# Opening of the attention pass reordered, and a load at a pass boundary cut into three parts

## The edit

In pass M's opening: the weights wML and wMK are issued when x tile 1 has landed instead of tile 0, and wQ and wKV after the third tile's statistics; the two memsets of GpSimd come first; block 1's x tiles 0 and 1 are issued before the wait for wMK. Block 1's statistics come behind block 0's roots, four before block 0's projections end, its norms and transposes are spread among block 0's N and V units, and block 2's first two tiles are normed and transposed (by DMA) ahead of block 1's projections. Block 2's other two tiles are placed at steps 2.6 and 3.6 instead of 2.5 and 5.0. The table of angles is copied by one broadcast DMA instead of eight, and the stores of the turned queries move from SyncE's queue to GpSimd's. Block 1's N units are copied by VectorE instead of ScalarE.

At the end of pass G: the last block's pairs 28 to 30 are made one behind the other on GpSimd; quarters 0 to 7 of `hu_first` are loaded when pair 29 is done, 12 to 15 next, and 8 to 11 last, behind the store of `ua`; the first merge's gate waits for the first load alone, its branch product for the other two. G's windows of the last block are set out over two turns, and the last `finish` comes behind the first later product.

```diff
@@ -108,25 +108,26 @@
         def pass_M(wreg, g_early):
             STAGE_A = [("T", t) for t in range(4)] + [("L", c) for c in range(3)] + [("K", 0), ("S", 0), ("K", 1), ("R", 0), ("S", 1)]
             STAGE_B = ([("X", 0), ("X", 1)] + [("N", i) for i in range(4)] + [("Q", i) for i in range(4)] + [("V", t) for t in range(4)])
-            OPEN = ([(0, ("stats", t)) for t in range(4)]
-                    + [(0, u) for u in (("norm", 0), ("norm", 1), ("T", 0), ("norm", 2), ("T", 1), ("norm", 3), ("T", 2), ("T", 3),
-                                        ("angles", 0), ("angles", 1), ("L", 0), ("L", 1), ("square", 0), ("L", 2), ("square", 1), ("K", 0), ("square", 2),
-                                        ("S", 0), ("square", 3), ("K", 1), ("root", 0), ("square", 4), ("scale", 0), ("R", 0), ("S", 1), ("root", 1),
-                                        ("turn_k", 0))]
-                    + [(1, ("stats", 0)), (1, ("stats", 1)), (0, ("X", 0)), (0, ("X", 1)), (0, ("scale", 1)), (1, ("norm", 0)), (1, ("norm", 1)),
-                       (0, ("turn_q", 0)), (1, ("angles", 0))]
-                    + [(0, ("Q", i)) for i in range(4)] + [(0, ("odd_q", 0)), (2, ("load", 0)), (2, ("load", 1)), (1, ("stats", 2)), (1, ("stats", 3))]
-                    + [(0, ("N", i)) for i in range(4)] + [(0, ("odd_k", 0)), (1, ("norm", 2)), (1, ("norm", 3)), (1, ("T", 0)), (1, ("T", 1)),
-                       (0, ("home_q", 0)), (0, ("store", 0)), (0, ("V", 0)), (0, ("V", 1)), (1, ("T", 2)), (1, ("T", 3)), (0, ("V", 2)), (0, ("V", 3)), (0, ("home_k", 0))]
-                    + [(1, ("L", 0)), (1, ("L", 1)), (1, ("square", 0)), (2, ("stats", 0)), (1, ("L", 2)), (1, ("square", 1)), (2, ("stats", 1)),
-                       (2, ("norm", 0)), (2, ("load", 2)), (1, ("K", 0)), (1, ("square", 2)), (1, ("S", 0)), (2, ("norm", 1)), (2, ("load", 3)), (1, ("square", 3)),
-                       (1, ("K", 1)), (1, ("root", 0)), (1, ("square", 4)), (1, ("scale", 0)), (1, ("R", 0)), (1, ("S", 1)), (1, ("root", 1)),
-                       (1, ("turn_k", 0)), (1, ("scale", 1)), (2, ("T", 0)), (2, ("T", 1)), (1, ("store", 0))])
-            SPAN = [(1, STAGE_B, 0.0, 9.0), (2, STAGE_A[4:], 11.0, 27.0), (2, STAGE_B, 29.0, 43.0), (3, STAGE_A[4:], 30.0, 60.0), (3, STAGE_B, 64.0, 88.0),
-                    (4, STAGE_A[4:], 64.0, 100.0), (4, STAGE_B, 104.0, 128.0), (5, STAGE_A[4:], 104.0, 134.0), (5, STAGE_B[:2], 146.0, 156.0),
-                    (6, STAGE_A[4:8] + STAGE_A[9:10], 138.0, 158.0), (5, STAGE_B[2:], 160.0, 174.0), (6, STAGE_A[8:9] + STAGE_A[10:], 176.0, 183.0), (6, STAGE_B, 186.0, 203.0),
+            OPEN = ([(0, ("stats", i)) for i in range(4)]
+                    + [(0, u) for u in (("norm", 0), ("norm", 1), ("T", 0), ("norm", 2), ("T", 1), ("norm", 3), ("T", 2), ("T", 3))]
+                    + [(2, ("load", 0)), (2, ("load", 1))]
+                    + [(0, u) for u in (("angles", 0), ("angles", 1), ("L", 0), ("L", 1), ("square", 0), ("L", 2), ("square", 1), ("K", 0), ("square", 2),
+                                        ("S", 0))]
+                    + [(0, u) for u in (("square", 3), ("K", 1), ("root", 0), ("square", 4), ("scale", 0), ("R", 0), ("S", 1), ("root", 1))]
+                    + [(1, ("stats", 0)), (1, ("stats", 1)), (0, ("X", 0)), (0, ("X", 1)), (0, ("turn_q", 0)), (1, ("stats", 2)), (1, ("stats", 3)), (0, ("turn_k", 0)), (0, ("scale", 1))]
+                    + [(1, ("norm", 0)), (1, ("norm", 1))] + [(0, ("Q", i)) for i in range(4)] + [(0, ("odd_q", 0)), (1, ("angles", 0))]
+                    + [(0, ("N", i)) for i in range(4)] + [(0, ("odd_k", 0)), (0, ("home_q", 0)), (1, ("T", 0)), (1, ("norm", 2)), (0, ("V", 0)), (0, ("V", 1)),
+                       (1, ("T", 1)), (1, ("norm", 3)), (0, ("V", 2)), (0, ("V", 3)), (0, ("home_k", 0)), (1, ("T", 2)), (1, ("T", 3)),
+                       (0, ("store", 0)), (2, ("stats", 0)), (2, ("stats", 1)), (2, ("norm", 0)), (2, ("load", 2)), (2, ("norm", 1)), (2, ("load", 3)), (2, ("T", 0)), (2, ("T", 1))]
+                    + [(1, u) for u in (("L", 0), ("L", 1), ("square", 0), ("L", 2), ("square", 1), ("K", 0), ("square", 2), ("S", 0), ("square", 3), ("K", 1),
+                                        ("root", 0), ("square", 4), ("scale", 0), ("R", 0), ("S", 1), ("root", 1), ("turn_k", 0), ("scale", 1))]
+                    + [(1, ("store", 0))])
+            STAGE_Q = STAGE_B[:2] + STAGE_B[6:10] + STAGE_B[2:6] + STAGE_B[10:]
+            SPAN = [(1, STAGE_B, 0.0, 9.0), (2, STAGE_A[4:], 10.5, 27.0), (2, STAGE_B, 31.0, 43.0), (3, STAGE_A[4:], 30.0, 60.0), (3, STAGE_B, 64.0, 88.0),
+                    (4, STAGE_A[4:], 64.0, 100.0), (4, STAGE_B, 104.0, 128.0), (5, STAGE_A[4:], 104.0, 134.0), (5, STAGE_Q[:2], 146.0, 156.0),
+                    (6, STAGE_A[4:8] + STAGE_A[9:10], 138.0, 158.0), (5, STAGE_Q[2:], 160.0, 174.0), (6, STAGE_A[8:9] + STAGE_A[10:], 176.0, 183.0), (6, STAGE_B, 186.0, 203.0),
                     (7, STAGE_A[4:], 186.0, 222.0), (7, STAGE_B, 226.0, 246.0)]
-            NORMS = {2: (-2.5, 5.0), 3: (14.0, 28.0), 4: (46.0, 60.0), 5: (74.0, 93.0), 6: (106.0, 126.0), 7: (156.0, 176.0)}
+            NORMS = {2: (0.0, 0.0, 2.6, 3.6), 3: (14.0, 28.0), 4: (46.0, 60.0), 5: (74.0, 93.0), 6: (106.0, 126.0), 7: (156.0, 176.0)}
             SHARE = {"T": 1.0, "L": 1.8, "K": 1.8, "S": 1.0, "R": 2.0, "X": 1.4, "N": 0.8, "Q": 0.8, "V": 0.8}
             PIECES = {"T": 8, "L": 8, "K": 8, "S": 3, "R": 8, "X": 3, "N": 2, "V": 2, "Q": 3}
 
@@ -144,17 +145,17 @@
                     if b < 7:
                         when[b + 1, ("angles", 0)] = x1 + 1.5
                     when[b, ("odd_k", 0)] = n3 + 1.2
-                    when[b, ("home_k", 0)] = n3 + 5.2
+                    when[b, ("home_k", 0)] = n3 + (2.5 if b == 1 else 5.2)
                     when[b, ("odd_q", 0)] = q3 + 1.2
                     when[b, ("home_q", 0)] = q3 + 1.3
-                for b, (lo, hi) in NORMS.items():
+                for b, ends in NORMS.items():
                     for t in range(4):
-                        at = lo + (hi - lo) * t / 3
-                        if b > 2 or t >= 2:
-                            when[b, ("stats", t)] = at - 1.9
-                            when[b, ("norm", t)] = at
-                        if b > 2 or t >= 2:
-                            when[b, ("T", t)] = at + 0.7
+                        at = ends[t] if len(ends) == 4 else ends[0] + (ends[1] - ends[0]) * t / 3
+                        if b == 2 and t < 2:
+                            continue
+                        when[b, ("stats", t)] = at - 1.9
+                        when[b, ("norm", t)] = at
+                        when[b, ("T", t)] = at + 0.7
                 for b in range(2, 8):
                     for t in range(4):
                         if b > 2:
@@ -163,8 +164,8 @@
                         when[b, ("square", k)] = when[b, ("L", k) if k < 3 else ("K", k - 3)] + 0.8
                     for c in range(2):
                         when[b, ("root", c)] = when[b, ("S", c)] + 0.7
-                        when[b, ("scale", c)] = when[b, ("S", c)] + 2.2
-                    when[b, ("turn_k", 0)] = when[b, ("R", 0)] + 1.8
+                        when[b, ("scale", c)] = when[b, ("S", c)] + (0.9 if b == 1 else 2.2)
+                    when[b, ("turn_k", 0)] = when[b, ("R", 0)] + (0.9 if b == 1 else 1.8)
                     when[b, ("store", 0)] = when[b, ("L", 2)]
                 return when
 
@@ -173,7 +174,7 @@
 
             def by_scalar(b, u):
 
-                return u[0] in ("Q", "N", "V") if b == 0 else b == 1 and u[0] in ("Q", "N")
+                return u[0] in ("Q", "N", "V") if b == 0 else b == 1 and u[0] == "Q"
 
             def size(u):
                 return 2 if u == ("S", 1) else PIECES[u[0]]
@@ -469,8 +470,7 @@
                             sp.wait_ge(*q_mul.at(b - 1, 3))
                             if b == 1:
                                 sp.wait_ge(*tr_out.at(0))
-                            for r in range(8):
-                                sp.dma_start(out=cs[16 * r:16 * r + 16, :, :], in_=tr[b]).then_inc(*cs_in.mark(b, by=16))
+                            sp.dma_start(out=cs[:], in_=tr[b].unsqueeze(0).broadcast_to([8, 16, 2, 512])).then_inc(*cs_in.mark(b, by=16))
                         elif (b, u) == (0, ("angles", 1)):
                             sp.wait_ge(*trig.at(1))
                             sp.dma_start(out=tr.rearrange("b i a n -> (b i) a n"), in_=oc[1][:]).then_inc(*tr_out.mark(0, by=16))
@@ -486,10 +486,6 @@
                         elif kind == "turn_k":
                             sp.wait_ge(*kr_mul.at(b, 2))
                             sp.dma_start(out=gl[b], in_=kr[112:128, :]).then_inc(*g_out.mark(b, by=16))
-                        elif kind == "turn_q":
-                            for r in range(2):
-                                sp.wait_ge(*q_rot.at(b, r))
```

(86 more changed lines are left out.)

## What the kernel has to compute

```python
h = rmsnorm(x, norm_in_g)
proj = h @ w_in
(cq, ckv, kr, gate_mla, gq, gk, gv, gk_low, gate_gla, merge_a, merge_b) = split_in(proj)
q = (rmsnorm(cq, q_norm_g) @ w_uq).reshape(b, s, 8, 96)          # 64 plain + 32 rotary
q_nope, q_rope = q[..., :64], rope(q[..., 64:], positions)
kv = (rmsnorm(ckv, kv_norm_g) @ w_ukv).reshape(b, s, 8, 128)
k_nope, v_mla = kv[..., :64], kv[..., 64:]
k_rope = rope(kr[:, :, None, :], positions)[:, :, 0, :]
o_mla = mla_attention(q_nope, q_rope, k_nope, k_rope, v_mla)      # causal softmax, 8 heads
y_a = (o_mla * silu(gate_mla)) @ w_mla_br
o_gla = rmsnorm(gla_chunked(gq, gk, gv, log_a), gla_norm_g)       # gated linear attention, 4 heads
y_b = (o_gla * silu(gate_gla)) @ w_gla_br
merged = sigmoid(merge_a) * y_a + sigmoid(merge_b) * y_b
x = x + merged @ w_out
e = rmsnorm(p @ w_ple, ple_norm_g)
x = x + sigmoid(rmsnorm(x, ple_gate_norm_g) @ w_ple_gate) * e
return rmsnorm(x, final_norm_g)
```

## Where the time went without the edit

| | us |
|---|---|
| time, median of 3 runs (1440.34 to 1441.54) | 1440.57 |
| the profiled execution's own time | 1440.8 |
| its span on the slowest core (8 cores: 1431.2 to 1439.1) | 1439.1 |
| TensorE (PE) busy | 1301.6 (90%) |
| ScalarE (ACT) busy | 771.0 (54%) |
| VectorE (DVE) busy | 719.5 (50%) |
| GpSimd (POOL) busy | 458.6 (32%) |
| mean granted TensorE clock of that core | 0.980 |

### Profiler output for the unedited kernel

One profiled execution on the slowest core, in us unless ns is written; L12 is line 12 of the kernel. 1 busy time (PEld: TensorE's weight loads), 2 busy tenths in 40 slices (PEclk: granted clock), 3 DMA queues, 4 the chain that ended last, 5 costly groups with the idle time before them and its releaser, 6 DMA issues.

```text
span 1439.1 us, 24459 instructions; the slowest of 8 cores (1431.2 to 1439.1 us)
## 1 busy us (share of the span) xinstructions
PE 1301.6 (90%) x6768; PEld 601.2 (42%) x6768; DVE 719.5 (50%) x950; ACT 771.0 (54%) x1167; POOL 458.6 (32%) x609
## 2 busy tenths in 40 slices
PE   3758889897899999999999699999999999999993
PEld 1324444444344444444444244444444444444441
DVE  4656454436444113655556344555555555555565
ACT  2547577776578986666666223333333333333343
POOL 2322122113203003455554233333333333333341
PEclk9989999999899999999999899999999999999997
DMA  8577558626324916678884526353534353534511
GB/s 206 156 185 163 148 113 181 154 89 158 84 83 113 160 61 161 132 159 204 175 184 104 115 85 184 77 137 75 133 80 137 77 139 81 140 81 81 126 47 61
DMA packets 123007, 180.84 MB, mean 126 GB/s; under 512 B 71663, under 2 KB 84352, under 8 KB 119680
## 3 DMA queue, kind: packets, MB, share of 16 engines
q1 hardware_dynamic: 103824, 138.32, 37.8%
q0 software_dynamic: 19056, 40.98, 14.5%
HBM read 124.15 MB, written 53.08 MB: 123 GB/s over the span
## 4 chain that ended last, share of the span: by engine, by line
PE 70%; issue 7%; ACT 7%; DVE 5%; DMA 4%; POOL 4%; SPq 1%; DVEq 0%; ACTq 0%; POOLq 0%
PE ps L1366 15%; PE ps L1506 8%; PE ps L418 7%; PE ps L1480 7%; PE ps L1373 7%; PE ps L437 7%; PE ps L329 5%; PE ps L876 3%; PE ps L893 3%; PE ps L1497 2%; ACT pT L647 2%; PE ps L375 1%; DMA hu<-hu 1%; DMA hTG<-x 1%; POOL hu L1042 1%
## 5 line engine op out<-in xcount | busy, mean ns | idle before, releaser
L647 ACT ACTIVATE pT<-ps 128x1024 bf16<-128x1024 f32 (+1 forms) x320 | 277.6, 894 | 114.7 <-PE ps L421 53.0
L418 PE MATMUL ps<-qT,kT 96*128 96x512 bf16 (+3 forms) x640 | 181.2, 352 | 18.7 <-ACT pT L647 11.5
L437 PE MATMUL ps<-pT,V 128*128 128x512 bf16 (+3 forms) x640 | 167.1, 350 | 2.9 <-DVE oc L739 2.8
L1366 PE MATMUL ps<-hu,wP 128*128 128x512 bf16 x512 | 122.5, 382 | 12.0 <-DMA hu<-hu 9.8
L1366 PE MATMUL ps<-wreg,wP 128*128 128x512 bf16 x512 | 120.9, 379 | 0.8 <-DVE t L1401 0.4
L1506 PE MATMUL ps<-wpg,x1nT 128*128 128x512 bf16 x512 | 117.4, 383 | 4.0 <-ACT x1nT L1677 4.0
L893 PE MATMUL ps<-hTG,wreg 128*128 128x512 bf16 x520 | 117.3, 379 | 1.4 <-ACT vs L1115 1.4
L1394 ACT ACTIVATE sa<-ps 128x512 bf16<-128x512 f32 x112 | 66.3, 592 | 96.2 <-DVE t L1401 52.1
L418 PEld LDWEIGHTS ps<-qT,kT 96*128 96x128 bf16 x640 | 62.7, 98 | 99.5 <-issue 60.1
L1609 POOL TENSOR_TENSOR stP<-stP,powc 128x1 f32<-128x1 f32 x64 | 32.8, 512 | 210.9 <-ACT junkP L1691 205.6
L1754 DVE TENSOR_TENSOR et<-et,sig 128x1024 f32<-128x1024 f32 x32 | 39.2, 1225 | 114.8 <-ACT sig L1684 114.7
(11 more groups left out here) (208 smaller groups left out, 2385.1 us busy)
## 6 DMA issues: line engine op xcount, KB each, us to landing
raw<-oc POOLq DMA_DIRECT2D x32, 512.0 KB, 4.5
xtP<-x SPq DMA_DIRECT2D x28, 512.0 KB, 5.3
out<-xtP SPq DMA_DIRECT2D x28, 512.0 KB, 4.0
xt<-x SPq DMA_DIRECT2D x26, 512.0 KB, 5.2
hTG<-hu SPq DMA_DIRECT2D x8, 1024.0 KB, 14.9
wreg<-hu SPq DMA_DIRECT2D x4, 2048.0 KB, 12.9
hu<-hu SPq DMA_DIRECT2D x3, 2048.0 KB, 13.3
hu<-hT SPq DMA_DIRECT2D x4, 1024.0 KB, 8.4
```

The lines of the kernel that those rows point to most:

```text
L418: ins = pe.matmul(ps[o][:, c0:512], lhsT=kT[0:96, 2 * i + hh, T * 128:(T + 1) * 128], rhs=qT[b % 2][0:96, 2 * i + hh, c0:512], start=True, ...
L437: ins = pe.matmul(ps[o][:, c0:512], lhsT=V[:, T, i, hh:hh + 2, :].rearrange("p a d -> p (a d)"), rhs=pT[:, f % 4, hh, c0:512], start=j == ...
L647: act.activation(out=pT[:, f % 4, :, c0:512], in_=big[:, score_bank(f):score_bank(f) + 2, c0:512], func=AF.Exp, scale=SCALE).then_inc(*pro ...
L1366: ins = pe.matmul(ps[b][:], lhsT=wP[:, k, w * 1024 + m * 128:w * 1024 + (m + 1) * 128], rhs=hus[g % 2][:, k, :], start=k == 0, stop=k == 7)
```

## Timing with the edit

Run time went down by 1.0%.

The changed kernel took 1427.35 us (median of 4 runs, 1426.87 to 1428.66) where the kernel before took 1441.05 us beside it: 13.7 us less, a ratio of 0.9896 with a 95% interval of 0.988 to 0.9911. The profiled execution has spans of 1419.6 to 1425.7 us on the eight cores, with granted clocks of 0.981 to 0.987.

The account below looks back on a forecast made before the run. The prediction took TensorE, busy in 90% of the span, to bound the kernel. Its terms summed as 1440.6 - 9 - 8 - 3 = about 1421 us, with 1411 to 1433 us expected 8 times in 10.

Parts of the forecast that it names:

- The seam: Start of the merge after pass G: gate quarters loaded ahead of the store of ua end TensorE's 9.8 us wait; credit 9 us.
- The hole in front of block 2: At 95.8 to 104.5 us: earlier issue of block 2's last DMA transpose shortens TensorE's 8.7 us wait; credit 8 us.
- The opening: Blocks 0 and 1: 25.7 us of waits for norms shrink, weights perhaps later; credit 2 to 4 us, uncertain in sign.
- Nothing downstream should return much: Behind the opening: little further gain was expected, since TensorE is nearly full there; no term in the sum.
- The route to slower: Opening: tile loads hold back weights, attention starts 12 us later, block 2's transposes stay late; 1444 us; slower given chance 0.04.

## Afterwards

### Why the prediction's range held while two of its three terms failed

The forecast was 1421 us (1411 to 1433), against 1427.35 measured: right in direction and inside the range, but the gain was 13.7 us and not 20, and nearly half of what came was in no term of the sum. The main cause of the outcome is two short waits of TensorE that mostly went away: for the reload of `hu_first` at the seam, and for the turned queries of block 5, which the forecast had not seen. A kernel with these two edits alone, and everything else as before, took 1430.0 us beside 1442.7 us, a ratio of 0.9909 against 0.9896 for the whole change.

- **The seam, credited with 9 us.** Right in mechanism, a little large in size. The forecast was that the gate's quarters, loaded ahead of the store, would end the wait for the reload. The wait of 9.8 us for the load became 1.2 us behind the gate on core 5, and the first eight matmuls went from 3.47 to 1.89 us because the clock was no longer at its lower level. The seam alone took 1434.8 us beside 1441.4 us, so it is worth about 7 us (the interval of that ratio, 0.9897 to 0.9985, would allow 2 to 15 us). The mean wait before was 8.2 us over the cores, not the 9.8 us of the slowest one, and in its place came 1.1 us of waiting for ScalarE's gates and 1.8 us (mean) for the last load. In another kernel with the old seam the wait was only 4.1 us in the mean, so the size of this term is known to a few microseconds. The Trainium skill, "TensorE: Matmul & The Clock Gate", section "Part 1: The HAM clock gate", says that the array runs at 1.2 GHz when it has been idle and at 2.4 GHz when busy; the trace agrees, with a granted clock of 0.50 and 3.47 us for eight matmuls behind the wait, and 1.00 and 1.89 us without it.
- **The hole in front of block 2, credited with 8 us.** This step failed. It said that SyncE issues the last DMA transpose of block 2 late, behind the stores of turned queries and eight table copies, and that moving these away closes the hole. With just that relief on the kernel before, the transpose was issued 6.1 us earlier and took 14.8 us instead of 8.4, landed 0.3 us later (core 5; in the means issued 5.1 us and landed 0.6 us earlier), and the time was 1442.2 beside 1441.4 us. In the whole change the wait fell only from 6.4 to 4.5 us. What it waited for then was the DMA's own duration: with two tile loads of 512 KB moved out of the way the wait fell to 0.4 us. Even that moved the end of attention by 1.5 us only, and the kernel's time by less than its uncertainty.
- **The opening, credited with 2 to 4 us.** This step failed too, and its sign was left open. Norms were waited for 7.4 us less, but weights 3.6 us and scaled latents 4.0 us more, and a lead of 3.9 us in block 0 was gone when VectorE copied block 1's `kr`. The second of these was in large part the store of the table of angles, issued behind four tile loads: 13.3 us to land instead of 6.4. With the store issued first that wait fell from 5.8 to 3.0 us, block 3's copy of `kr` came 0.2 us earlier, and the time was 1426.9 us. The change with block 5's old order took 1435.0 us and the seam without any change to pass M 1434.8 us: opening, queue and weights together are worth nothing that shows, and by the intervals a few microseconds at most.
- **"Nothing downstream should return much."** This step failed as well, and it put at nothing the term that was missing. The diff reorders one block in the middle, 250 us behind the opening: queries ahead of keys in block 5. The trace before had the price in its waits between 112 and 400 us, 5.8 us for the turned queries on core 5 and 6.9 in the mean. Putting the old order back cost 7.6 us (1435.0 against 1427.4) and brought that wait back to 7.0 us in the mean. The turned queries go into place behind a move of the half heads, and that move needs the last copy of the queries. With queries first this copy ended 5.4 us earlier (mean of the cores), and the move was no longer behind a DMA transpose for which SyncE waited until the norm of a tile of block 7 was made, another 2.7 us.
- **The route to slower** asked for an opening 12 us late. It was at most 2 us late by block 1, with 3.6 us more of waiting for weights and 4.0 for the scaled latents.

So the time landed in the range by luck: an unseen term of about 7 us stood in for two that were not there. What stays open is what takes the leads of 1 to 5 us made in the first blocks away again until block 3 or 5. With the two loads moved, waits for ScalarE's attention weights and for block 1's values, 2.3 and 1.4 us, came up where the wait for the transposes had been; no run isolates what takes the rest, nor which of the seam's edits carries its gain.

### What to carry to other kernels

Before a DMA is counted as late because it was issued late, ask how long it takes once issued: an issue 6.1 us earlier into full queues moved a landing by 0.3 us, and moving two neighbours' loads took the wait away. For each line of a diff, look up the wait of the stage where it acts, also where the title of the change does not point; a single wait of 6.9 us, on every core, once in the run, is easily hidden in totals. When several issues are merged into one row, look up what the issuing engine waited for between them before the row's length is called a cost of the issue. A lead made in a warm-up phase is not a gain until a mark some blocks later still shows it, by more than two profiles of the same code differ.

### What the runs showed of the hardware

The issue of one DMA transpose took SyncE 1.22 us (median of the 672 in the kernel before), and now and then more, as the 3.46 us of the last one of block 2 in the changed kernel. SyncE works off its issues in order, so a wait in it holds what stands behind: 6.9 us for one norm in block 5 of the kernel before. One DMA transpose took 13.8 us from issue to landing (mean of the cores) with two loads of 512 KB beside it and 7.2 us without them. One broadcast DMA of the table of angles took 0.63 to 0.75 us to issue in place of 3.6 to 5.1 us for eight; with the stores of turned queries moved to GpSimd as well, that changed the time by nothing (ratio 1.0006).
